# Up products of four feed-forward stages as seven half-token products instead of eight

**Trace summary.** The page is one execution under the profiler, slowest core; times in us unless marked ns, Lnnn a source line. Parts: engine busy times, 40 slices in busy tenths (PEclk is TensorE's granted clock), DMA queues, the critical chain, the costliest instruction groups (busy, mean ns, idle before and its releaser), DMA issues.

```text
span 3377.4 us, 52667 instructions
## 1 busy us (share of the span) xinstructions
PE 3326.5 (98%) x21190; PEld 2905.9 (86%) x21190; DVE 1765.8 (52%) x2430; ACT 1412.5 (42%) x2396; POOL 290.0 (9%) x157
## 2 busy tenths in 40 slices
PE   8999999999999999999999999999999999999999
PEld 7887876788889888976788889889999998899998
DVE  5442556654425443456654426746665277476643
ACT  4222445533224332445542225465443354654432
POOL 0000022100000000022100001210000022100000
PEclk9999999999999999999999999999999999999999
DMA  3333321223323332321223323212332321122322
GB/s 119 93 110 115 106 63 57 70 84 96 93 94 93 94 93 94 96 73 57 76 76 97 94 91 91 57 48 76 93 93 86 103 76 51 60 82 87 93 88 88
DMA packets 330735, 287.46 MB, mean 85 GB/s; under 512 B 9697, under 2 KB 326201, under 8 KB 330581
## 3 DMA queue, kind: packets, MB, share of 16 engines
q1 hardware_dynamic: 330117, 284.17, 28.0%
q10 hardware_dynamic: 464, 1.10, 0.1%
HBM read 283.10 MB, written 5.27 MB: 85 GB/s over the span
## 4 chain that ended last, share of the span: by engine, by line
PE 93%; DVE 3%; ACT 3%; issue 1%; DMA 1%; ACTq 0%; DVEq 0%; SPq 0%
PE ps L609 22%; PE ps L610 22%; PE ps L611 22%; PE ps L662 3%; PE ps L660 3%; PE ps L661 3%; PE ps L715 2%; PE ps L1837 2%; PE ps L1839 1%; PE ps L1838 1%; PE ps L1422 1%; PE ps L719 1%; PE ps L1461 1%; PE ps L1446 1%; DVE m_aconv L2286 1%
## 5 line engine op out<-in xcount | busy, mean ns | idle before, releaser
L601 DVE TENSOR_TENSOR wlo<-raw,whi 128x1024 fp32r<-128x1024 f32 (+1 forms) x412 | 495.1, 1202 | 1090.6 <-ACT whi L594 1087.6
L609 PE MATMUL ps<-xhi,whi 128*128 128x512 f32 (+2 forms) x3088 | 1064.3, 345 | 0.0
L610 PE MATMUL ps<-xlo,whi 128*128 128x512 f32 (+2 forms) x3088 | 1055.5, 342 | 0.0
L611 PE MATMUL ps<-xhi,wlo 128*128 128x512 f32 (+2 forms) x3088 | 1051.8, 341 | 0.0
L594 ACT ACTIVATE whi<-raw 128x1024 fp32r<-128x1024 f32 (+1 forms) x493 | 511.9, 1040 | 1112.1 <-PE ps L611 1012.3
L609 PEld LDWEIGHTS ps<-xhi,whi 128*128 128x128 f32 x3088 | 582.1, 188 | 85.3 <-issue 16.8
L611 PEld LDWEIGHTS ps<-xhi,wlo 128*128 128x128 f32 x3088 | 580.8, 188 | 69.3
L610 PEld LDWEIGHTS ps<-xlo,whi 128*128 128x128 f32 x3088 | 581.5, 188 | 66.1 <-issue 0.5
L609 PE MATMUL ps<-hhi,whi 128*128 128x512 f32 (+2 forms) x1056 | 359.0, 340 | 1.4 <-issue 1.4
L610 PE MATMUL ps<-hlo,whi 128*128 128x512 f32 (+2 forms) x1056 | 358.1, 339 | 0.0
L611 PE MATMUL ps<-hhi,wlo 128*128 128x512 f32 (+2 forms) x1056 | 357.7, 339 | 0.0
(11 more groups left out here) (281 smaller groups left out, 5087.3 us busy)
## 6 DMA issues: line engine op xcount, KB each, us to landing
raw<-in_ffn_w_up_dram SPq DMA_DIRECT2D x176, 512.0 KB, 3.6
raw<-in_ffn_w_down_dram SPq DMA_DIRECT2D x120, 512.0 KB, 3.4
raw<-in_w_in_dram SPq DMA_DIRECT2D x94, 512.0 KB, 3.7
raw<-in_ffn_w_gate_dram SPq DMA_DIRECT2D x88, 512.0 KB, 3.7
raw<-in_w_out_dram SPq DMA_DIRECT2D x32, 512.0 KB, 3.4
raw<-in_ffn_w_down_dram SPq DMA_DIRECT2D x24, 256.0 KB, 2.7
tbias_scratch<-rev_scratch SPq DMA_DIRECT2D x1, 3072.0 KB
y<-tbias_scratch SPq DMA_DIRECT2D x6, 512.0 KB, 4.7
```

What stands on the lines that cost most here:

```text
L601: eng.tensor_tensor(lo[:, 0:n], raw[slot][:, 0:n], hi[:, 0:n].bitcast(F32), ALU.subtract).then_inc(b.s.weights_split, 1)
L609: pe.matmul(o, wh, hi[:, t0:t0 + w], start=first, stop=False)
L610: pe.matmul(o, wh, lo[:, t0:t0 + w], start=False, stop=False)
L611: ins = pe.matmul(o, wl, hi[:, t0:t0 + w], start=False, stop=last)
```

**Starting point.**

| | before |
|---|---|
| median of 3 runs | 3380.77 us |
| the profiled execution | 3379.17 us |
| its span in the profile | 3377.4 us |
| TensorE busy | 3326.5 us (98%) |
| VectorE busy | 1765.8 us (52%) |
| ScalarE busy | 1412.5 us (42%) |

**Task.**

```python
def swiglu(x, w_gate, w_up, w_down):
    return (jax.nn.silu(x @ w_gate) * (x @ w_up)) @ w_down
```

**Modification.** Strassen's scheme in Winograd's form multiplies two 2 x 2 block matrices with seven block products instead of eight. In iterations 1 to 10 of the four stages without convolution, the up granules q = 2 and 3 are computed so (`pe_strassen`). A 2 x 2 block here is two input row blocks by two output column blocks of the weights, and two input row blocks by two halves of 256 tokens of the activations. A granule so has 2 times 7 products of 256 columns, three matmuls each: 42 matmuls of 256 columns in the place of 24 of 512.

- Four sums of weight blocks for each granule are made by VectorE from `raw` (`sums_split`, four instructions of 256 elements), rounded by ScalarE (`sums_hi`, 1024 elements), and their rest is made by VectorE (`sumlo`, 1024 elements).
- Four sums of activation blocks for each stage (`t_sums`, `t_hi`, `t_lo`) need the activations scaled by their gains in float32 first (`x_scaled`, ScalarE).
- The seven products are put together by VectorE (`combine`), and the product with `r` then reads that result.
- Buffers for these lie over the late part of `hhi` and `hlo`. So hidden values are kept in `hf`, only the first ten chunks of them are split inside the loop (`hidden_hi`, `hidden_lo`, one chunk in an iteration), and the other twelve after it.

The diff, cut (allocation and semaphores left out):

```diff
+STRASSEN_GRAN = 2 * (UP_ITERS - 1) + 1
+EARLY = UP_ITERS - 1
...
+        sumhi = [ab(f"sumhi{i}", [P, 1024], F32R) for i in range(2)]
+        sumlo = [ab("sumlo0", [P, 1024], F32R), wlo[2]]
+        hf = ab("hf", [P, KF, TM])
+        area.close()
+        xg = hf[:, 4:4 + KD, 0:SEQ]
...
+        def pe_strassen(pe, b, l, f, i, q):
+            n = f.hb(l) // KF
+            pe.wait_ge(b.s.weights_split, f.gb(l) + 4 * i + q + 1 + CR)
+            pe.wait_ge(b.s.sums_split, STRASSEN_GRAN * n + 2 * i + q - 3)
+            pe.wait_ge(b.s.t_lo, 4 * n + 4)
+            if q == 2:
+                pe.wait_ge(b.s.hidden_free, f.ev(l) + 2 * i + 2)
+            hw = SEQ // 2
...
+            for a in range(2):
+                kp = 2 * (q - 2) + a
+                for bank, h, first, last, wt, mv in (
+                        (4, 0, True, True, w(2 * a, 0), xs(2 * kp, 0)),
+                        (5, 1, True, False, w(2 * a + 1, 0), xs(2 * kp + 1, 0)),
+                        (7, 0, True, False, ws(3, a), xs(2 * kp + 1, 1)),
+                        (7, 1, False, True, w(2 * a + 1, 1), ts(3, kp)),
+                        (6, 0, True, False, ws(0, a), ts(0, kp)),
+                        (5, 0, False, True, ws(1, a), ts(1, kp)),
+                        (6, 1, False, True, ws(2, a), ts(2, kp))):
+                    ins = part_mm(pe, ps[:, bank, h * hw:h * hw + hw], *wt, *mv,
+                                  q == 2 and a == 0 and first, q == 3 and a == 1 and last)
...
-                    pe_up_granule(pe, b, l, f, i, q)
+                    (pe_up_granule if q < 2 or b.conv else pe_strassen)(pe, b, l, f, i, q)
...
+            def sums_hi(count, q):
+                act.wait_ge(b.s.sums_made, count)
+                act.activation(sumhi[q % 2][:, :], wsum[:, :], ACT.Copy).then_inc(b.s.sums_hi, 1)
+            def hidden_hi(k):
+                act.wait_ge(b.s.hidden_done, f.hb(l) + k + 1)
+                h = bass.ds(k, 1)
+                act.activation(hhi[:, h, 0:b.T].rearrange("p a t -> p (a t)"),
+                               hf[:, h, 0:b.T].rearrange("p a t -> p (a t)"),
+                               ACT.Copy).then_inc(b.s.hidden_hi, 1)
+            def x_scaled():
+                for c in range(KD):
+                    ins = act.activation(xg[:, c, :], x[:, c, OFF[g]:OFF[g] + SEQ], ACT.Copy,
+                                         scale=gain(PRE[KIND_AT[g]], l, c))
+                ins.then_inc(b.s.x_scaled, 1)
+            def t_hi():
+                act.wait_ge(b.s.t_made, n + 1)
+                for j in range(4):
+                    act.activation(thi[:, j, :, :], tsum[:, j, :, :], ACT.Copy).then_inc(b.s.t_hi, 1)
 
...
+                if not b.conv:
+                    sums_hi(STRASSEN_GRAN * n + 2 * i + 1, 2)
+                    if not isinstance(i, int):
+                        hidden_hi(i - 1)
+                    return
...
-            silu(0)
-            hi_split(1, 1)
+            if not b.conv:
+                x_scaled()
+                hi_split(1, 1)
+                silu(0)
+                t_hi()
+            else:
+                silu(0)
+                hi_split(1, 1)
             hidden(0)
             if g == 0:
                 act_constants(act)
             with act.Fori(1, UP_ITERS) as i:
                 hi_split(i, 3)
+                if not b.conv:
+                    sums_hi(STRASSEN_GRAN * n + 2 * i, 3)
                 silu(i)
                 hi_split(i + 1, 0)
                 hi_split(i + 1, 1)
                 hidden(i)
+            if not b.conv:
+                act.wait_ge(b.s.granules_done, gb + UP_GRAN + CR)
+                act.wait_ge(b.s.sums_split, STRASSEN_GRAN * (n + 1))
+                for k in range(EARLY, KF):
+                    hidden_hi(k)
             act_out(act, b, g, gb + UP_GRAN, f.gb2(l) + UP_GRAN // 2, DOWN_Q, 3)
...
+            def sums_split(i, q, count):
+                v = raw[q % 2][:, :].rearrange("p (a k o c) -> p a k o c", a=2, k=2, o=2)
+                a11, a12, a21, a22 = v[:, :, 0, 0, :], v[:, :, 1, 0, :], v[:, :, 0, 1, :], v[:, :, 1, 1, :]
+                s4 = wsum[:, :].rearrange("p (j a c) -> p j a c", j=4, a=2)
+                dve.wait_ge(b.s.weights_landed[q % 2], 16 * (f.gb2(l) + 2 * i + q // 2) + 16)
+                if q == 3:
+                    dve.wait_ge(b.s.sums_split, count - 1)
+                elif not isinstance(i, int):
+                    dve.wait_ge(b.s.sums_split, count - 1)
+                ch(dve.tensor_tensor(s4[:, 0, :, :], a21, a22, ALU.add))
+                ch(dve.tensor_tensor(s4[:, 2, :, :], a11, a21, ALU.subtract))
+                ch.wait()
+                ch(dve.tensor_tensor(s4[:, 1, :, :], s4[:, 0, :, :], a11, ALU.subtract))
+                ch.wait()
+                dve.tensor_tensor(s4[:, 3, :, :], a12, s4[:, 1, :, :], ALU.subtract).then_inc(b.s.sums_made, 1)
+                lo_split(i, q)
+                dve.wait_ge(b.s.sums_hi, count)
+                dve.tensor_tensor(sumlo[q % 2][:, :], wsum[:, :], sumhi[q % 2][:, :].bitcast(F32),
+                                  ALU.subtract).then_inc(b.s.sums_split, 1)
+            def combine():
+                hw = SEQ // 2
+                def both(bank):
+                    return ps[:, bank, :].rearrange("p (a t) -> p a t", a=2)
+                flat = SS[:, :, :].rearrange("p i t -> p (i t)")
+                u = S[1][:, 0:SEQ].rearrange("p (a t) -> p a t", a=2)
+                c0, step = 4 * (TM + META) + hw, TM + META - hw
+                cross = flat[:, c0:c0 + 2 * step].rearrange("p (a t) -> p a t", a=2)[:, :, 0:hw]
+                p1 = S[1][:, 0:hw]
+                ch(dve.tensor_copy(p1, ps[:, 4, 0:hw]))
+                ch.wait()
+                ch(dve.tensor_tensor(SS[:, 0:5:4, 0:hw], both(5), p1.unsqueeze(1).to_broadcast([P, 2, hw]), ALU.add))
+                ch.wait()
+                ch(dve.tensor_tensor(u, both(6), S[0][:, 0:hw].unsqueeze(1).to_broadcast([P, 2, hw]), ALU.add))
+                ch.wait()
+                ch(dve.tensor_tensor(cross, both(7), u, ALU.add))
+                ch(dve.tensor_tensor(S[5][:, hw:2 * hw], ps[:, 6, 0:hw], u[:, 1, :], ALU.add))
+                ch.wait()
+            def hidden_lo(k):
+                dve.wait_ge(b.s.hidden_hi, f.hb(l) + k + 1)
+                dve.tensor_tensor(hlo[:, bass.ds(k, 1), 0:b.T].rearrange("p a t -> p (a t)"),
...
+            def t_sums():
+                v = xg.rearrange("p (k a) t -> p k a t", a=2)
+                hw = SEQ // 2
+                b11, b12, b21, b22 = v[:, :, 0, 0:hw], v[:, :, 0, hw:], v[:, :, 1, 0:hw], v[:, :, 1, hw:]
+                t = tsum
+                dve.wait_ge(b.s.x_scaled, n + 1)
+                ch(dve.tensor_tensor(t[:, 0, :, :], b12, b11, ALU.subtract))
+                ch(dve.tensor_tensor(t[:, 2, :, :], b22, b12, ALU.subtract))
+                ch.wait()
+                ch(dve.tensor_tensor(t[:, 1, :, :], b22, t[:, 0, :, :], ALU.subtract))
+                ch.wait()
+                dve.tensor_tensor(t[:, 3, :, :], b21, t[:, 1, :, :], ALU.subtract).then_inc(b.s.t_made, 1)
+            def t_lo():
+                for j in range(4):
+                    dve.wait_ge(b.s.t_hi, 4 * n + j + 1)
+                    dve.tensor_tensor(tlo[:, j, :, :], tsum[:, j, :, :], thi[:, j, :, :].bitcast(F32),
+                                      ALU.subtract).then_inc(b.s.t_lo, 1)
...
+                    if not isinstance(i, int):
+                        combine()
+                        dve.sem_inc(b.s.hidden_free, 1)
                     for o in range(2):
                         if isinstance(i, int):
                             w = b.T // 2
...
-                        ch(dve.tensor_tensor(tview(b, S[4 + o][:, 0:b.T]), pview(b, 4 + 2 * o),
-                                             tview(b, r[:, 0:b.T]), ALU.mult))
+                        ch(dve.tensor_tensor(S[4 + o][:, 0:b.T], S[4 + o][:, 0:b.T], r[:, 0:b.T], ALU.mult))
                     ch.wait()
-                    dve.sem_inc(b.s.hidden_free, 1)
+                    if isinstance(i, int):
+                        dve.sem_inc(b.s.hidden_free, 1)
+                if not b.conv:
+                    sums_split(i + 1, 2, STRASSEN_GRAN * n + 2 * i + 1)
+                    for o in range(2):
+                        dve.wait_ge(b.s.silu_done, f.hb(l) + 2 * i + o + 1)
+                        dve.tensor_tensor(hf[:, bass.ds(2 * i + o, 1), 0:b.T].rearrange(
+                            "p a t -> p (a t)"), S[4 + o][:, 0:b.T], S[2 + o][:, 0:b.T],
+                            ALU.mult).then_inc(b.s.hidden_done, 1)
+                    if not isinstance(i, int):
+                        hidden_lo(i - 1)
+                    return
...
             gate(0)
+            if not b.conv:
+                t_sums()
             lo_split(1, 1)
+            if not b.conv:
+                t_lo()
             up(0)
             if g == 0:
                 dve_constants(dve, ch)
```

(24 more changed lines are left out.)

28 lines of the change are left out of this document (added).

**Effect.** New time over old: 1.0148, so slower.

The changed kernel takes 3432.4 us (median of 4 runs, 3428.4 to 3437.7) against 3380.8: a ratio of 1.0148, 95% interval 1.0135 to 1.0161. It is slower by 1.5%, 52 us, where 3460 was forecast, 79 more than before. The profiled execution took 3434.35 us, 55 more than that of before.

A forecast was written before the change was run, and what follows sets the result against it. The prediction took TensorE to bound the kernel before and VectorE's chain to bound the changed up loop. Loop +26, starts +34 and ends +21 gave 81 us on 3379.2, so 3460 us; range 3415 to 3497, held at about 0.8.

The forecast's parts named there:

- The lower bound, 3415: Whole kernel: low edge of the forecast, with waits of 0.04, hand-overs of 0.05 and a pass of 21.8 us.
- What TensorE saves: Up loop: half-width granules take 4.98 us instead of 5.56, so TensorE alone needs 21.08 us an iteration, 1.16 less.
- VectorE bounds the pass: Up loop: VectorE's ordered chain makes a pass 22.97 us, not 22.24; +26 us over 36 passes.
- Prices on VectorE and ScalarE: Instruction lengths, waits and hand-overs read from the earlier trace; 0.13 us taken for a dependent wait, as in a loop.
- The starts: Pass 1 of four stages: TensorE idles for activation sums and splits, 8.4 us later each, +34 us.
- The ends: First down granules of four stages: D3's split queues behind thirteen hidden splits, +5.2 us each, +21.
- idle time of 4 to 5 us ahead of D2: Expected profile sign at stage ends: TensorE idle before D2 as well as before D3.
- The clock's fall: Rival, 0.09: TensorE's pauses drop its clock to half rate, costing 4 us in each of four stages, 3476 us.
- TensorE bounds the loop, the ends remain: Rival, 0.07: loop passes each gain 1.16 us (-42), ends cost +55, total 3393 us.
- Faster: Rival, 0.08: VectorE's work is hidden in the loop and starts likewise, so 46 us are saved, 3334 us.
- Bounds by weight loads: Rival, 0.02: half-width matmuls wait on weight loads, a granule takes 5.75 us, total near 3490 us.
- dearer instructions: Rival, 0.05: strided reads or two-bank additions on VectorE cost 0.15 us more each, 78 us more, near 3540.

The follow-up runs named there:

- e5: Changed kernel with VectorE's and ScalarE's loop reordered, next pass's first weights rounded ahead of `silu` and split ahead of `gate`: 3397.0 us, ratio 1.0038.
- e8: e5 with the last pass written out apart, pass 1 made plainly while activation sums are prepared, and work queued in TensorE's order: 3344.4 us, ratio 0.9888.
- e9: Changed kernel with only the earlier hidden chunk's split (and its rounding) moved, on VectorE from between the weight sums to behind `gate`: 3407.5 us, ratio 1.0071.
- e1: Changed kernel with the split of (1, 1) put ahead of the activation sums on VectorE and ScalarE: 3446.9 us, ratio 1.019.
- e2: Changed kernel with down granules D3 and D4 split between the late hidden chunks: 3407.1 us, ratio 1.0072.
- e3: Changed kernel with thirty idle 256-column matmuls on TensorE in the pause between D2 and D3: 3425.7 us, ratio 1.0134.

**Why the prediction was right, and where it was not.**

The sign and the mechanism were right, and the time lies in the range; the size was 28 us too high, and the parts were further off than the sum. The lower bound, 3415, had been worked out with waits of 0.04 and a pass of 21.8 us, and the waits and the pass came out near these (0.03 to 0.04 at most places, 21.96).

- **What TensorE saves** was right: 21.08 us for a pass, which e5 and e8 show.
- **VectorE bounds the pass** was right as a mechanism (e9). The failed step is its size, in "Prices on VectorE and ScalarE": "I take 0.13" for a wait, and 0.13 and 0.16 for the hand-overs. In the loop of after the waits inside `combine` are 0.03 to 0.04: L1354 starts at 830.13 and lasts 0.691, L1356 starts at 830.85. Sums to ScalarE is 835.54 + 0.43 to 836.00, back is 836.00 + 1.06 to 837.10. Only at two seams is there more, 0.15 and 0.23 in brackets above. So `combine` took 3.08 us to its successor instead of 3.36, the sums 1.68 instead of 1.89, the round trip 1.13 instead of 1.35; the product with `r`, 1.53 instead of 1.42, went the other way. The first `sumlo` starts 9.86 after the pass's begin instead of 10.45, the second ends at 16.83 instead of 17.86. The pass is 21.96 us instead of 22.97, and 36 of them give 36 us less than forecast: all of the error, and more. VectorE is busy for 17.3 us of a pass where 16 was forecast.
- **Why 0.13 was the wrong row.** The earlier trace rows had two prices, and I took the one "in a loop". Being in a loop doesn't decide. In the finer records of before, the waiting L1211 has its wait in an instruction of the sequencer (2404.05) which works out the address of the column of `par` that depends on i, and starts 0.106 behind it. The instructions inside `combine` have fixed addresses and wait themselves; what the sequencer has to work out for them ran during the one before (L323 at 830.14, while L1354 ran). Where one of the new instructions has an instruction of the sequencer that waits in front of it, the gap is 0.15 (an increment, ahead of L1436) or 0.23 (two instructions, ahead of L1329); in the earlier trace rows it is 0.12 to 0.14. The trace of after has the old case too, unchanged:

```profile
2457.22 3.04 DVE L1401 SCALAR_TENSOR_TENSOR S<-S,par 128x528 f32<-128x528 f32 x4 [0.41 <-ACT S L1131]
2460.38 1.23 DVE L637 TENSOR_TENSOR wlo<-raw,whi 128x1024 fp32r<-128x1024 f32 x1
```

 That the difference lies in the address is read from these records; no run changed it alone.
- **The starts**: 34 forecast, 34.2 measured, but by two errors that cancel. That is luck. The chain was 0.8 us shorter at (1, 2), which started 21.09 us after the second norm in the second stage instead of 21.85; counted from (0, 3), it started at the same time in all four stages, within 0.1 us. In the second and fourth the clock fell behind the second pause, and (1, 2) took 2.3 and 1.5 us longer; in the first 1.1 us were lost ahead of (1, 3). In the third nothing came on top, and its start cost 7.4. Where the clock fell behind the first pause, it slowed (1, 1) and cost nothing, since TensorE then waited for (1, 2) anyway. e1 and e8 bear out that the chain, not its parts, sets the start.
- **The ends**: the mechanism was right (e2), the wait smaller (in the second stage D3 starts 21.3 us behind D0 instead of 21.9, so 4.6 late instead of 5.2; of this 4.1 stand ahead of D3 and 0.5 at D2), and the clock's fall added 1.6 to 2.7 us (e3), so 26.4 instead of 21. Of the forecast signs the idle time of 4 to 5 us ahead of D2 did not come: it was 0.2.
- **The rivals.** The clock's fall, given 0.09 as a case of its own, did happen, beside the forecast: at starts and ends, to 0.50, in stretches of up to 6.8 us. Its price of 4 us a stage, 16 in all, was near: D3 took 9.6 us longer in the four stages than at full clock in e3, and (1, 2) took 3.8 longer. By the rule that was cited for it (the Trainium skill, "TensorE: Matmul & The Clock Gate", Part 1: an idle array goes back to half rate) it was possible; the trace now agrees, with 0.50 behind pauses of 4.2 and 3.9 us. The pause of 2.08 us that was taken there for the longest of before is not: there is one of 3.07 near the start (18.00 to 21.07), and the clock stays at 1.00 behind it too. "TensorE bounds the loop, the ends remain", 3393, is nearly e5, with 3397. "Faster", 3334, did not come in this order, but VectorE's work can be hidden, as its busy time allowed: e8 takes 3344. Bounds by weight loads and dearer instructions did not show: the strided sums last 0.42 to 0.43 and the additions from two banks 0.69, as the plain rows do.

**What to carry to other kernels.**

An engine that is busy for three quarters of a pass can still bound it: lay its instructions in their order on a line from one granule's end to the next one's operands, and follow buffers that are refilled round the loop too, since such a cycle bounds a pass without touching the engine that is meant to be the bottleneck. A scheme that needs prepared operands loses at the first pass and the last what it gains in the middle; let the first pass run plainly while the operands are made, and queue the splits in the order in which they are asked for. A pause of TensorE costs more than its length when the clock falls behind it and the matmuls that follow are themselves on the critical path.
